# Gate products of a recurrent stage as four 64x64 quarters of the array, evicted in halves

**Profiler page.** How to read it: one execution, slowest core, us unless ns; L and a number is a source line. 1 busy time by engine, 2 the same in 40 slices (tenths; PEclk the granted TensorE clock), 3 DMA queues, 4 the chain that set the end, 5 groups by cost and what they waited for, 6 DMA issues and landing times.

```text
span 778.5 us, 11578 instructions
## 1 busy us (share of the span) xinstructions
PE 730.6 (94%) x4361; PEld 354.9 (46%) x4361; DVE 410.1 (53%) x1121; ACT 218.0 (28%) x512; POOL 212.0 (27%) x246
## 2 busy tenths in 40 slices
PE   9999999899999999999999479999999999999485
PEld 6555556566666655555655322232222322233131
DVE  0776677765875854866664753233332333221366
ACT  3565646413362363211111101111111111101132
POOL 1011111010231233111211274554445544411111
PEclk9999999999999999999999679999999999999887
DMA  8911030130110016873214969999999999998196
GB/s 318 336 56 42 28 124 1 28 142 5 58 61 0 1 55 235 309 274 122 96 54 166 376 223 379 408 417 412 419 412 415 415 416 416 416 408 351 55 387 241
DMA packets 36506, 176.68 MB, mean 227 GB/s; under 512 B 8164, under 2 KB 14492, under 8 KB 26186
## 3 DMA queue, kind: packets, MB, share of 16 engines
q1 hardware_dynamic: 27058, 157.36, 51.3%
q0 software_dynamic: 8960, 17.24, 5.9%
q10 hardware_dynamic: 432, 1.34, 0.4%
HBM read 158.93 MB, written 27.35 MB: 239 GB/s over the span
## 4 chain that ended last, share of the span: by engine, by line
PE 73%; DVE 12%; ACT 5%; DMA 5%; issue 4%; SPq 1%; POOL 0%; DVEq 0%; POOLq 0%; ACTq 0%
PE PS L2079 22%; PE PS L2095 11%; PE PS L1908 6%; PE PS L1900 6%; PE PS L1886 4%; PE PS L1736 4%; PE PS L1867 3%; DMA BIG<-ypair 2%; PE PS L1737 2%; PE PS L1856 2%; DVE RD L1155 2%; PE PS L1720 2%; PE PS L1948 1%; DMA cst<-in_cst 1%; PE PS L2116 1%
## 5 line engine op out<-in xcount | busy, mean ns | idle before, releaser
L2079 PE MATMUL PS<-BIG,RD 128*32 128x512 f32 x1536 | 171.8, 599 | 2.4 <-issue 1.6
L817 POOL DMA_INDIRECT RD<-xtab,rot x92 | 93.3, 1014 | 28.1 <-issue 28.1
L2079 PEld LDWEIGHTS PS<-BIG,RD 128*32 128x32 f32 x1536 | 48.4, 111 | 108.4 <-issue 108.4
L2095 PE MATMUL PS<-BIG,RD 128*32 128x512 f32 x672 | 86.8, 592 | 0.0
L1622 DVE SCALAR_TENSOR_TENSOR RD<-RD,PS 128x256 f32<-128x256 f32 x25 | 10.5, 421 | 127.8 <-ACT RD L1075 127.8
L1736 PE MATMUL PS<-BIG 128*128 128x512 f32 x128 | 66.1, 598 | 0.7 <-DMA BIG<-in_wqkv 0.7
L716 POOL TENSOR_TENSOR stat<-stat,mhalf 128x1 f32<-128x1 f32 (+1 forms) x27 | 15.5, 575 | 186.3 <-DVE stat L1145 84.0
L1900 PE MATMUL PS<-BIG 128*128 128x512 f32 x128 | 61.1, 624 | 0.0
L841 POOL DMA_INDIRECT ypair<-RD,pids x25 | 25.7, 1027 | 130.0 <-DVE RD L1638 108.2
L1908 PE MATMUL PS<-BIG 128*128 128x512 f32 x128 | 57.8, 595 | 0.2 <-DVE xin L1418 0.2
L1886 PE MATMUL PS<-BIG 128*128 128x344 f32 x192 | 57.3, 454 | 0.0
(11 more groups left out here) (307 smaller groups left out, 1059.2 us busy)
## 6 DMA issues: line engine op xcount, KB each, us to landing
BIG<-in_wexp SPq DMA_DIRECT2D x33, 2048.0 KB, 21.1
BIG<-in_wexp SPq DMA_DIRECT2D x29, 1024.0 KB, 23.0
BIG<-ypair SPq DMA_DIRECT2D x8, 1024.0 KB, 11.0
xin<-in_x SPq DMA_DIRECT2D x13, 512.0 KB, 3.7
BIG<-in_wxy SPq DMA_DIRECT2D x4, 1024.0 KB, 4.8
xin<-in_wexp SPq DMA_DIRECT2D x4, 1024.0 KB
BIG<-x2d SPq DMA_DIRECT2D x1, 4096.0 KB
out_y<-RD SPq DMA_DIRECT2D x8, 512.0 KB, 5.5
```

Of the source, the lines that this page charges most:

```text
L817: pool.indirect_dma_start(xg[:, p3, j * CHUNK_D:(j + 1) * CHUNK_D], None, xtab.rearrange("t (q e) -> (t q) e", q=NQ), bass.IndirectOffsetO ...
L2079: o = MM(PS[own, 2 + p2, :], xgT[:, p2, at:at + STRIP], wgu[expert(n, j) % NG][:, k * 512:(k + 1) * 512], start=(k == 0), stop=(k == KD - 1))
L2095: o = MM(PS[own, 5 + half, :], hT[:, p2, k, own], wdn[expert(n, j) % ND][:, at:at + 512], start=(k == 0), stop=(k == KF - 1))
```

**Starting point.**

- time, median of 3 runs: 795.99 us (792.17 to 797.22)
- span of the profiled execution: 778.5 us
- TensorE matmul: 730.6 us busy (94%)
- VectorE: 410.1 us (53%)
- ScalarE: 218.0 us (28%)
- GpSimd: 212.0 us (27%)
- chain that ended last: PE 73%, DVE 12%, ACT 5%, DMA 5%, issue 4%
- recurrent stage: about 163 to 294 us of the span

**Task.**

```python
LRU_WIDTH, LRU_HEADS, LRU_BLOCK = 512, 8, 64

def rglru(xl, conv_buf, h0, w_conv, b_conv, w_a, b_a, w_x, b_x, lam):
    xpad = jnp.concatenate([conv_buf.astype(xl.dtype), xl], axis=1)
    c = b_conv + w_conv[0] * xpad[:, 0:T]
    for j in range(1, CONV_WIDTH):
        c = c + w_conv[j] * xpad[:, j:j + T]
    cb = c.reshape(B, T, LRU_HEADS, LRU_BLOCK)
    r = jax.nn.sigmoid(jnp.einsum('bthi,hij->bthj', cb, w_a).reshape(B, T, LRU_WIDTH) + b_a)
    i = jax.nn.sigmoid(jnp.einsum('bthi,hij->bthj', cb, w_x).reshape(B, T, LRU_WIDTH) + b_x)
    log_a = -LRU_C * r.astype(jnp.float32) * jax.nn.softplus(-lam.astype(jnp.float32))
    a = jnp.exp(log_a)
    b = jnp.sqrt(-jnp.expm1(2.0 * log_a)) * (i * c).astype(jnp.float32)
    # h_t = a_t * h_(t-1) + b_t; the output is gelu(yg) * h
```

**Patch.** Each chunk's gates are made as four products with 64x64 weights, one on each quarter of the array. Bank 6 gets what comes from the first 64 input channels, bank 7 what comes from the second; the second gate's halves are written crosswise (`b ^ g`). One semaphore increment of 2 after the fourth product stands for both gates, and ScalarE evicts each gate in two halves of 64 partitions. A chunk's products wait for all evictions of the chunk before. The third chunk of tiles 0 to 2 is made one step later, and in the last tile the square of the previous tile's output comes after the third chunk and not after the second.

```diff
--- before.py
+++ after.py
@@ -39,7 +39,7 @@
 PAST_LEN = 2048
 AHEAD = KD - 1
 GATES_IN_Y = 3
-GATES_AT = [(3, 4, 5), (0, 1, 2), (0, 1, 2), (5, 6, 7)]
+GATES_AT = [(3, 4, 6), (0, 1, 3), (0, 1, 3), (5, 6, 7)]
 SBANK = (3, 4, 5, 7)
 NWARM = 18
 N_GROUPS = 4
@@ -997,11 +997,13 @@
                 dv = drv[:, f, :]
                 for c in range(3):
                     cols = slice(c * CHUNK, (c + 1) * CHUNK)
-                    act.wait_ge(gt_ps, 6 * f + 2 * c + 1)
-                    A(trs[:, cols], PS[:, 6, 0:CHUNK], ACT.Tanh, bias=dv[:, 0:1], scale=0.5).then_inc(gate_ok, 1)
                     act.wait_ge(gt_ps, 6 * f + 2 * c + 2)
-                    A(tib[:, cols], PS[:, 7, 0:CHUNK], ACT.Tanh, bias=dv[:, 1:2], scale=0.5).then_inc(gate_ok, 1)
-                    if c == 1 and f >= 1:
+                    for g, gate in enumerate((trs, tib)):
+                        for b in range(2):
+                            own, at = slice(64 * b, 64 * b + 64), 64 * (b ^ g)
+                            o = A(gate[own, cols], PS[at:at + 64, 6 + b, 0:CHUNK], ACT.Tanh, bias=dv[own, g:g + 1], scale=0.5)
+                        o.then_inc(gate_ok, 1)
+                    if c == (2 if f == NFT - 1 else 1) and f >= 1:
                         square_out(f - 1)
                 act.wait_ge(gate_ok, 6 * f + 6 + 1)
                 if f == NFT - 1:
@@ -1848,13 +1850,14 @@
                 p = f % 2
                 if c == 0:
                     pe.wait_ge(conv_ok, f + 1)
+                pe.wait_ge(gate_ok, 6 * f + 2 * c + 1)
+                cols = slice(c * CHUNK, (c + 1) * CHUNK)
                 for g in range(2):
-                    if c > 0:
-                        pe.wait_ge(gate_ok, 6 * f + 2 * (c - 1) + g + 2)
-                    elif g == 0:
-                        pe.wait_ge(gate_ok, 6 * f + 1)
-                    MM(PS[:, 6 + g, 0:CHUNK], wgate[:, p, g * P:(g + 1) * P], cT[:, c * CHUNK:(c + 1) * CHUNK],
-                       start=True, stop=True).then_inc(gt_ps, 1)
+                    for b in range(2):
+                        own, to = slice(64 * b, 64 * b + 64), 64 * (b ^ g)
+                        at = g * P + 64 * b
+                        o = MM(PS[to:to + 64, 6 + b, 0:CHUNK], wgate[own, p, at:at + 64], cT[own, cols], start=True, stop=True)
+                o.then_inc(gt_ps, 2)
 
             def xl(f):
                 p = f % 2
@@ -1862,7 +1865,7 @@
                 pe.wait_ge(xl_ok, 3 * f + 1)
                 for k in range(KD):
                     if f <= GATES_IN_Y and k in GATES_AT[f - 1]:
-                        gates(f - 1, k - GATES_AT[f - 1][0])
+                        gates(f - 1, GATES_AT[f - 1].index(k))
                     for c in range(3):
                         o = MM(PS[:, c, 0:CHUNK], wxy[p][:, k, 0:P], xT_all[:, k, c * CHUNK:(c + 1) * CHUNK],
                                start=(k == 0), stop=(k == KD - 1))
@@ -1881,7 +1884,7 @@
                     if (f, k) == (0, 6):
                         decode_values()
                     if f >= GATES_IN_Y and k in GATES_AT[f]:
-                        gates(f, k - GATES_AT[f][0])
+                        gates(f, GATES_AT[f].index(k))
                     for c in range(3):
                         o = MM(PS[:, 3 + c, 0:CHUNK], wxy[p][:, k, P:2 * P], xT_all[:, k, c * CHUNK:(c + 1) * CHUNK],
                                start=(k == 0), stop=(k == KD - 1))
```

**Predicted.** The recurrent stage was taken as bound by the serial loop, with TensorE binding at the third tile's gates. +2.6, of which +1.5 kept, +2.6 again (+4.1) and about 0.6 gave +4.7 us: 800.5 us, range 795 to 809.

**Outcome.** Change in run time: +1.1%.

The changed kernel takes 802.67 us (median; 799.13 to 805.72), the kernel before 794.4 us (792.17 to 797.22): the ratio on record is 1.0107, 95% interval 1.0066 to 1.0148, some 8 us slower. The profiled execution of the changed kernel took 805.72 us, with a span of 803.9.

The account below looks back on a forecast made before the run.

Parts of the forecast that it names:

- the likeliest class, within 1%: Whole kernel: time within 1% of before, chance 0.80; slower by over 1% had 0.17, faster by over 1% 0.03.
- the main term: Recurrent stage: ScalarE's evictions, 2.2 us a chunk instead of 1.1, make each tile enter the loop 2.6 us later.
- TensorE gains 6 us, a chunk taking 0.65 us instead of 1.17: Gate products on TensorE: four overlapping quarters take about 0.65 us instead of 1.17, 6 us less over 12 chunks.
- Fewer partitions make an eviction no cheaper, so a chunk costs 2.2 us instead of 1.1: Gate evictions on ScalarE: 0.547 us on 128 partitions, few no cheaper; 2.2 us a chunk, all after the last product.
- Each serial loop grows by 2.6 us: First and third loops: third chunk starts at 7.25 us instead of 5.8, its eviction ends at 10.3 instead of 7.7.
- In the tile that TensorE binds, 1.1 us come back: Up to the third tile's gates: TensorE keeps +1.5 of the first loop's +2.6, through 0.7 stall a tile and shorter gates.
- At the last gates, bank waits and the moved square add 0.6 us: At the last tile's gates: two bank waits and the moved square add about 0.6 us to +4.1, making +4.7.
- That the quarters don't overlap (812 us): Gate products: without overlap a chunk takes over 2 us and the kernel about 812; no separate chance given.
- That TensorE's gain stays (792 us): Recurrent stage: evictions' delay disappears in slack, TensorE's gain stays less the stalls, about 792 us; no separate chance given.

Follow-up runs that it names:

- the kernel with the places put back: Changed kernel with only the third chunk of gates of tiles 0 to 2 again one projection step after the second, not two; 799.81 us, ratio 1.0079.

**Why the prediction was right, and which terms were too small.**

**The main cause.** The change doubles ScalarE's evictions of the gates, from two of 128 partitions a chunk (547 ns each) to four of 64 (542 ns each), and all four start only after the last product. These evictions stand on the serial path that runs from one tile's gates over ScalarE, the scan and the convolution to the next tile's gates. Call the time from one tile's first gates to the next tile's a loop, and what follows the last tile's first gates, up to the last multiply of the tile's output, the tail. The serial path, not TensorE, sets two of the three loops (TensorE waits at the end of each: 0.7 us at the longest before, 4.0 after), and each of the two grew by 3.0 us. With the four evictions made two again and all else as changed, the recurrent stage, which is the three loops and the tail, took 111.6 us, against 119.4 changed and 107.0 before. With full-size products but four evictions it took 124.1 us and the kernel 2.1% longer than before (1.0179 to 1.0246), so the quarters themselves are no cost.

**The forecast.** I predicted 800.5 us (+4.7 on 796), a change of under 1%, and 795 to 809 as the range. It measured 802.67 us, ratio 1.0107 (1.0066 to 1.0148): the direction and the range held, the likeliest class, within 1%, was missed by a hair. The mechanism of the main term was right, but that the total came so close is luck in part: in the recurrent stage the sum was 4.7 us and the trace shows 12.4, and the timed runs grew by 8.3. Term by term, in that stage:

- *TensorE gains 6 us, a chunk taking 0.65 us instead of 1.17.* From the start of a chunk's products to the next projection step it takes 0.74 instead of 1.16, but the steps on either side lose about 0.1 us each: TensorE's weight loads stand idle for 0.48 us before the group and 0.53 us after it. Where nothing waited the net gain was 0.25 us a chunk, which makes some 3 us over 12 chunks, half of the forecast. The Trainium skill (TensorEngine Tiling (Array Packing), Key Properties) says that a change of tiling mode drains the engine; the trace agrees, with these 0.48 and 0.53 us without a weight load.
- *Fewer partitions make an eviction no cheaper, so a chunk costs 2.2 us instead of 1.1.* Right: 2.22. The Trainium skill (same page, PSUM Bottleneck) warns that tiling speeds up the matmuls and not the evacuation of PSUM. That is this case.
- *Each serial loop grows by 2.6 us.* It grew by 3.0. The third chunk starts 7.6 us after the first and not 7.25, since the group takes 0.74 us and not 0.65 and two projection steps beside it 3.67 us and not 3.5. Of the 3.0, 1.2 to 1.3 are the later place of the third chunk: with the third chunk made one step after the second again the loops measured 28.7 and 28.5 us instead of 30.0 and 29.7.
- *In the tile that TensorE binds, 1.1 us come back.* By the forecast's own terms (three groups shorter by 0.52 us, 0.7 us of stall) it would be 0.9. The term had the wrong sign: that stretch grew by 1.7 us. The prediction saw the wait for the convolution grow and priced it at nothing beyond its length. It grew from 0.7 to 4.0 us, and the granted clock after it was 0.50 (1.2 GHz) for 5 us. With five throwaway products in that wait the clock stayed at 1.00 (2.4 GHz) and the stretch took 31.05 us instead of 33.03. Even so it was only 0.3 us shorter than before (31.05 against 31.31), because the quarters gain so little net and one wait for the banks takes 0.5 us of it back. The Trainium skill (TensorE: Matmul & The Clock Gate, HAM oscillation — how this bites in real kernels) describes such idle gaps in front of slow matmuls, there in waits for a DMA; the trace agrees for the waits of 4.0 and 3.8 us, here for VectorE.
- *At the last gates, bank waits and the moved square add 0.6 us.* They added 4.7: some 1.2 by the clock after the second long wait (3.8 us), and 3.1 by the square. I had counted the square's own 1.06 us only in part, and not that GpSimd's sum (2.38 us) waits for it and the next square for the sum. With the square back behind the second chunk the tail fell from 26.7 to 23.6 us, and the ratio to before measured 1.0057 (1.0025 to 1.0088). Before the change TensorE's last projection set when the next square started, so that path had slack which the change used up.

The single effects overlap (an earlier gate also shortens the wait and so can spare the clock), so they aren't to be added. That holds for the 7.8 us of the two evictions too: about 2 of them are the clock that stayed up in the tile that TensorE binds.

**The rivals.** That the quarters don't overlap (812 us) is refuted by 0.74 us a chunk. That TensorE's gain stays (792 us) is refuted by its waits for the convolution, which took 0.7 us at the longest before and 4.0 after.

**What stays open.** The stage lost 12.4 us, the timed runs 8.3 (by the interval 5.2 to 11.8). Two traces of the kernel before repeat the stage within 0.1 us but differ by 14.4 us in what follows, so single traces can't say whether some 4 us come back there. Nor do the runs settle why the clock fell after one wait of over 2 us and not after another.

**What to carry to other kernels.**

Before splitting a product for TensorE's sake, count the evictions that the split makes: here a tile of 64 partitions cost ScalarE as much as one of 128 (542 against 547 ns). A layout that one instruction can still evict whole, or a second engine for half of the evictions, would be the things to try; neither was tried here. Ask which loop ends last where the saved time would be; time saved on the engine that waits becomes a longer wait, and a longer wait on TensorE can halve its clock for the work behind it (granted 0.50 for 5 us after 4.0 us of wait). And when an instruction is moved one place later, follow who waits for it through all engines, above all who may not overwrite its result yet.

**What the runs showed of the hardware.**

- Four 64x64 float32 products of 344 columns on the four quarters take 0.74 us to the start of the next full product; two full ones take 1.16. Among full products the net gain is smaller, 0.25 us a group, since the full products on both sides lose about 0.1 us each.
- An eviction of 64 partitions by 344 columns takes ScalarE 542 ns, one of 128 partitions 547.
- The clock fell after waits of 4.0, 2.25 and 2.08 us on TensorE (granted 0.50, 0.60 and 0.62 in the stretches behind them), and after one of 2.55 us (0.66) but not after one of 2.75 us (1.00). After the waits of 2.08 to 2.55 us the gate products still ran at full speed (0.81 us) and the step behind them slowly, so the shares are means over both levels. Within these lengths the length alone doesn't decide. Here are four of these stretches, in the columns named above (PEclk is the third number from the right):

```profile
214.38:218.70 4.32, 4.32 (x14) 2.06 (x14) 2.88 (x3) 2.17 (x4) 0.00 (x0) 0.60 0.00 0
275.58:279.85 4.27, 4.27 (x15) 1.86 (x15) 3.08 (x3) 2.17 (x4) 0.00 (x0) 0.62 0.00 0
```

```profile
214.09:218.70 4.61, 4.61 (x26) 2.34 (x27) 2.87 (x3) 2.05 (x5) 0.00 (x0) 1.00 0.00 0
272.65:277.69 5.04, 5.04 (x22) 1.99 (x22) 3.07 (x3) 0.99 (x2) 0.00 (x0) 0.66 0.00 0
```

The first two are of the kernel with the places put back, the others of the one with two evictions.
